# Delta rule's output with tokens on the partitions, its squares summed by ScalarE, scaled per token, then turned; finer signals in attention; halves of two splits moved

**Profiler page.** How to read it: one execution, slowest core, us unless ns; L and a number is a source line. 1 busy time by engine, 2 the same in 40 slices (tenths; PEclk the granted TensorE clock), 3 DMA queues, 4 the chain that set the end, 5 groups by cost and what they waited for, 6 DMA issues and landing times.

```text
span 986.3 us, 19444 instructions
## 1 busy us (share of the span) xinstructions
PE 976.1 (99%) x8172; PEld 958.1 (97%) x8172; DVE 621.7 (63%) x619; ACT 475.8 (48%) x528; POOL 86.0 (9%) x76
## 2 busy tenths in 40 slices
PE   9999999999999999999999999999999999999997
PEld 8999999999999999999999999999999999999996
DVE  6755555799955576555557755555789477555554
ACT  7643434656543464343446544434647374434343
POOL 0210101000000011010100210101002102100000
PEclk9999999999999999999999999999999999999999
DMA  9775656454432366656565656566551255656551
GB/s 296 230 236 176 207 176 209 133 171 129 129 129 86 108 192 215 212 172 211 172 211 171 207 177 213 170 213 204 170 171 47 84 177 186 227 179 203 180 191 43
DMA packets 136325, 172.84 MB, mean 175 GB/s; under 512 B 4325, under 2 KB 123866, under 8 KB 136282
## 3 DMA queue, kind: packets, MB, share of 16 engines
q1 hardware_dynamic: 135808, 171.63, 54.1%
q10 hardware_dynamic: 474, 0.58, 0.2%
HBM read 171.15 MB, written 1.05 MB: 175 GB/s over the span
## 4 chain that ended last, share of the span: by engine, by line
PE 95%; DVE 2%; ACT 1%; issue 1%; POOL 0%; POOLq 0%; ACTq 0%; DVEq 0%
PE bank L365 26%; PE bank L370 26%; PE bank L366 26%; PE bank L735 6%; PE bank L1546 3%; PE bank L975 1%; PE bank L962 1%; PE bank L1606 1%; DVE w_lo L336 1%; PE bank L2113 1%; PE bank L951 0%; PE bank L1622 0%; PE bank L1610 0%; ACT work L1729 0%; PE bank L1636 0%
## 5 line engine op out<-in xcount | busy, mean ns | idle before, releaser
L336 DVE TENSOR_TENSOR w_lo<-raw,w_hi 128x2048 fp32r<-128x2048 f32 x152 | 349.7, 2301 | 174.2 <-ACT w_hi L322 174.1
L365 PE MATMUL bank<-h_hi_rest,w_hi 128*128 128x256 f32 x1428 | 393.3, 278 | 0.6 <-DVE h_lo_rest L507 0.6
L366 PE MATMUL bank<-h_lo_rest,w_hi 128*128 128x256 f32 x1428 | 392.0, 277 | 0.0
L370 PE MATMUL bank<-h_hi_rest,w_lo 128*128 128x256 f32 x1428 | 384.2, 277 | 0.0
L322 ACT ACTIVATE w_hi<-raw 128x2048 fp32r<-128x2048 f32 x159 | 303.4, 1909 | 151.0 <-PE bank L370 143.9
L365 PEld LDWEIGHTS bank<-h_hi_rest,w_hi 128*128 128x128 f32 x1428 | 268.1, 188 | 1.3 <-DVE h_lo_rest L507 0.8
L366 PEld LDWEIGHTS bank<-h_lo_rest,w_hi 128*128 128x128 f32 x1428 | 268.1, 188 | 0.0
L370 PEld LDWEIGHTS bank<-h_hi_rest,w_lo 128*128 128x128 f32 x1428 | 263.5, 188 | 0.1
L365 PE MATMUL bank<-act_hi,w_hi 128*128 128x256 f32 x480 | 132.5, 276 | 0.0
L366 PE MATMUL bank<-act_lo,w_hi 128*128 128x256 f32 x480 | 132.5, 276 | 0.0
L370 PE MATMUL bank<-act_hi,w_lo 128*128 128x256 f32 x480 | 132.5, 276 | 0.0
(11 more groups left out here) (285 smaller groups left out, 1243.2 us busy)
## 6 DMA issues: line engine op xcount, KB each, us to landing
raw<-in_ffn_w_up SPq DMA_DIRECT2D x44, 1024.0 KB, 5.3
raw<-in_ffn_w_down SPq DMA_DIRECT2D x44, 1024.0 KB, 4.8
raw<-in_ffn_w_gate SPq DMA_DIRECT2D x43, 1024.0 KB, 5.3
raw<-in_hyb_w_in SPq DMA_DIRECT2D x14, 1024.0 KB, 5.4
raw<-in_swa_w_qkv SPq DMA_DIRECT2D x6, 1024.0 KB, 5.0
raw<-in_hyb_w_out SPq DMA_DIRECT2D x4, 1024.0 KB, 5.1
raw<-in_swa_w_o SPq DMA_DIRECT2D x4, 1024.0 KB, 5.2
out<-work SPq DMA_DIRECT2D x4, 256.0 KB, 2.1
```

The lines of the kernel that those rows point to most:

```text
L336: nc.vector.tensor_tensor(w_lo[slot(ch)][:], raw[:, slot(ch), :], w_hi[slot(ch)][:].bitcast(F32), ALU.subtract).then_inc(lo_split, 1)
L365: nc.tensor.matmul(out_ap, w_hi[s][:, wcols], mv_hi, start=start, stop=False, skip_group_check=True)
L366: i = nc.tensor.matmul(out_ap, w_hi[s][:, wcols], mv_lo, start=False, stop=False, skip_group_check=True)
L370: return nc.tensor.matmul(out_ap, w_lo[s][:, wcols], mv_hi, start=False, stop=stop, skip_group_check=True)
```

**Starting point.**

| what | value |
|---|---|
| median of 3 runs | 988.01 us (987.76 to 988.63) |
| the profiled execution's own time | 988.23 us |
| its span in the profile | 986.3 us |
| TensorE (PE) busy | 976.1 us, 99% of the span |
| VectorE (DVE) busy | 621.7 us, 63% |
| ScalarE (ACT) busy | 475.8 us, 48% |
| GpSimd (POOL) busy | 86.0 us, 9% |
| mean granted clock of TensorE | 0.999 |
| the 16 DMA engines' packets, queue q1 | 54.1% of the span |

**Task.**

```python
for li in range(DEPTH):
    x = x + 0.5 * swiglu(rmsnorm(x, ffn1_norm[li]), ...)
    h = rmsnorm(x, mix_norm[li])
    if li % 2 == 0:
        x = x + hybrid_gdn_shortconv(h, ...)
    else:
        x = x + sliding_window_attention(h, ...)
    x = x + 0.5 * swiglu(rmsnorm(x, ffn2_norm[li]), ...)
return rmsnorm(x, final_norm)
...
# the end of hybrid_gdn_shortconv
q = l2norm(q.reshape(b_, t_, GDN_HEADS, GDN_HEAD_DIM))
...
o = gated_delta_chunked(q, k, v, beta, g)
o = o * lax.rsqrt(jnp.mean(o * o, axis=-1, keepdims=True) + RMS_EPS)
o = (o * out_norm.astype(jnp.float32) * jax.nn.silu(zf)).reshape(b_, t_, GDN_VAL)
y_sc = sc_b * causal_dwconv(sc_c * sc_h, sc_conv_w)
return jnp.concatenate([o, y_sc], axis=-1) @ w_out
...
# the core of sliding_window_attention
s = jnp.einsum("bnqhgd,bnkhd->bnhgqk", qb, kb) * (d ** -0.5)
s = jnp.where(valid[None, :, None, None], s, -jnp.inf)
mx = jnp.maximum(jnp.max(s, axis=-1, keepdims=True), sink)
e = jnp.exp(s - mx)
p = e / (jnp.sum(e, axis=-1, keepdims=True) + jnp.exp(sink - mx))
o = jnp.einsum("bnhgqk,bnkhd->bnqhgd", p, vb)
```

**Patch.** The delta rule's output is computed with the tokens on the partitions instead of the head's channels: the operands of its products change places. The sum of its squares over the channels, which TensorE formed with a column of ones, is accumulated by ScalarE while it squares, one instruction for each head; VectorE joins it with the sums of q's squares, scales the output per token, and TensorE turns it with four transposes for each half of the tokens. The diagonal matrices and TensorE's products with ones that spread the factors over the channels, and the multiplication behind them, go. One mask of the inverse ("left1", the mask for level 2) is made before VectorE's split of a weight chunk instead of behind it. In attention the signals for scores, for transposed probabilities and for their copies are given bank by bank, and the last transpose of q stands ahead of the probabilities of group 1. In the two norms that follow a mixer, the low split of the first weight chunk is done in two halves by rows, one before the last pair and one behind it.

```diff
@@ -410,8 +410,8 @@
                         pe.wait_ge(pairs_ready[0], pairs_ready[1] + kt // 2 + 1)
                     for ft in range(HG):
                         step(kt, ft, kt + ft == 0, False, 0)
-                pe.wait_ge(lo_split, number(ch) + 1)
                 for half in range(2):
+                    pe.wait_ge(*(rows if rows is not None and half == 0 else (lo_split, number(ch) + 1)))
                     for ft in range(HG):
                         for kt in range(half * KT // 2, (half + 1) * KT // 2):
                             last = step(kt, ft, False, kt == KT - 1, 1)
@@ -513,7 +513,7 @@
             for j in range(PAIRS):
                 if early_split is not None and j == PAIRS - 1:
-                    split_lo(dve, (early_split[0] + 1, 0))
+                    split_lo_half(dve, (early_split[0] + 1, 0), 0, True, row_half_split)
                 dve.wait_ge(*ready[j])
                 pair = xT[:, 2 * j:2 * j + 2, :].rearrange("p a b -> p (a b)")
                 if bias is None:
@@ -529,6 +529,8 @@
                 if j:
                     norm_lo(dve, n, j - 1)
             norm_lo(dve, n, PAIRS - 1)
+            if early_split is not None:
+                split_lo_half(dve, (early_split[0] + 1, 0), 1, True, row_half_split)
         def norm_sum(dve, n):
@@ -746,7 +748,9 @@
...
                 last.then_inc(w_used, 1)
-            column_chunk(pe, (c0, 0), GATE, h_hi, h_lo, (h_ready, PAIRS * n))
+            mixed = n > 0 and stages[n - 1][0] != "ffn"
+            column_chunk(pe, (c0, 0), GATE, h_hi, h_lo, (h_ready, PAIRS * n),
+                         rows=(row_half_split, 1 + n // 3) if mixed else None)
             if f == 0:
...
@@ -890,7 +894,7 @@
                     (8, 0): ["left3"], (8, 1): ["right3"], (9, 0): ["left4"], (9, 1): ["right4"],
                     (10, 0): ["left5"], (10, 1): ["right5"], (11, 0): ["last_left", "v_turn"],
                     (11, 1): ["last_right", "k_turn"], (12, 0): ["attention", "solve0"],
-                    (12, 1): ["state", "out0"], (13, 0): ["correction", "o_sum0"], (13, 1): ["solve1"]}
+                    (12, 1): ["state", "out0"], (13, 0): ["correction"], (13, 1): ["solve1"]}
         def hyb_tensor_phase(pe, name):
             mm = nc.tensor.matmul
...
                 for b in range(TB):
                     for h in range(HEADS):
                         n = b * HEADS + h
-                        mm(AUX2[:, n:n + 1], tokens(kq_sq, b, h), o_par[:, 1:2], start=(n == 0), stop=False,
-                           skip_group_check=True)
+                        i = mm(AUX2[:, n:n + 1], tokens(kq_sq, b, h), o_par[:, 1:2], start=True, stop=True)
+                i.then_inc(q_summed, 1)
             if name == "attention":
                 pe.wait_ge(v_scaled, 1)
...
@@ -1032,7 +1036,7 @@
             if name == "out0":
                 pe.wait_ge(pairs_masked, 2)
                 for h in range(HEADS):
-                    i = mm(head(ACC[2], h), one(y_tok, 0, h), one(attn, 0, h), start=True, stop=True)
+                    i = mm(head(ACC[2], h), one(attn, 0, h), one(y_tok, 0, h), start=True, stop=True)
                 i.then_inc(o_ready, 1)
             if name == "correction":
                 pe.wait_ge(state_ready, 1)
...
@@ -1043,7 +1047,7 @@
                 pe.wait_ge(qg_ready, 1)
                 for h in range(HEADS):
-                    mm(head(ACC[3], h), head(state, h), head(qg_t, h), start=(h == 0), stop=False,
+                    mm(head(ACC[3], h), head(qg_t, h), head(state, h), start=(h == 0), stop=False,
                        skip_group_check=True)
                 pe.wait_ge(rhs_ready, 1)
                 for h in range(HEADS):
@@ -1052,27 +1056,16 @@
             if name == "out1":
                 pe.wait_ge(y_copied, 2)
                 for h in range(HEADS):
-                    i = mm(head(ACC[3], h), one(y_tok, 1, h), one(attn, 1, h), start=False, stop=True,
+                    i = mm(head(ACC[3], h), one(attn, 1, h), one(y_tok, 1, h), start=False, stop=True,
                            skip_group_check=True)
                 i.then_inc(o_ready, 1)
-            if name[:5] == "o_sum":
-
-                b = int(name[5:])
-                pe.wait_ge(o_squared, b + 1)
-                if b:
-                    pe.wait_ge(o_scaled, b)
+            if name[:6] == "o_turn":
+
+                b = int(name[6:])
+                pe.wait_ge(o_normalised, b + 1)
                 for h in range(HEADS):
-                    n = b * HEADS + h
-                    i = mm(AUX2[:, n:n + 1], sq[:, 2 + b, h * P:(h + 1) * P], o_par[:, 0:1], start=False, stop=True,
-                           skip_group_check=True)
-                i.then_inc(o_summed, 1)
-            if name[:5] == "o_row":
-                b = int(name[5:])
-                pe.wait_ge(o_diagonal, b + 1)
-                if b:
-                    pe.wait_ge(o_final, b)
-                mm(AUX[:], ones[:], o_diag[:, b * 512:(b + 1) * 512], start=True, stop=True) \
-                  .then_inc(o_rows_ready, 1)
+                    i = nc.tensor.transpose(head((AUX, AUX2)[b], h), one(o_rows, b, h), ident)
+                i.then_inc(o_turned, 1)
         def hyb_vector_phase(dve, name):
             v = nc.vector
...
                                                scalar=tiny[:, T_NEGC, n:n + 1], in1=one(rhs, 1, h),
                                                op0=ALU.mult, op1=ALU.add)
                 i.then_inc(rhs_ready, 1)
+                dve.wait_ge(q_summed, 1)
+                v.tensor_scalar(ty(T_Y), AUX2[:, 0:NS], EPS * DK * 1e-6, None, ALU.add).then_inc(vector_step, 1)
+                dve.wait_ge(vector_step, next(steps))
+                o_scale(dve, 0)
+
+        def o_scale(dve, b):
+
+            o = slice(b * HEADS, (b + 1) * HEADS)
+            dve.wait_ge(o_squared, b + 1)
+            nc.vector.scalar_tensor_tensor(out=tiny[:, T_OS, o], in0=tiny[:, T_X, o], scalar=1.0 / DK,
+                                           in1=tiny[:, T_Y, o], op0=ALU.mult, op1=ALU.add).then_inc(o_scaled, 1)
         def hyb_scalar_phase(act_e, name):
             a = nc.scalar.activation
@@ -1253,7 +1257,11 @@
             if name in ("out0", "out1"):
                 b = int(name[3:])
                 act_e.wait_ge(o_ready, b + 1)
-                a(sq[:, 2 + b, :], ACC[2 + b][:], ACT.Square).then_inc(o_squared, 1)
+                for h in range(HEADS):
+                    n = b * HEADS + h
+                    i = a(head(sq[:, 2 + b, :], h), head(ACC[2 + b], h), ACT.Square,
+                          accum_out=tiny[:, T_X, n:n + 1])
+                i.then_inc(o_squared, 1)
         def hyb_pool(pool):
...
             conv_tiles, head_tiles = [4, 5, 6, 7], [0, 1, 2, 3]
             out_part(0, conv_tiles, [0], True)
             hyb_tensor_phase(pe, "out1")
+            hyb_tensor_phase(pe, "o_turn0")
             out_part(0, conv_tiles, [1], False)
-            hyb_tensor_phase(pe, "o_sum1")
             out_part(1, conv_tiles, [0], True)
-            hyb_tensor_phase(pe, "o_row0")
             out_part(1, conv_tiles, [1], False)
-            hyb_tensor_phase(pe, "o_row1")
+            hyb_tensor_phase(pe, "o_turn1")
             out_part(2, conv_tiles, [0], True)
             out_part(2, conv_tiles, [1], False)
...
@@ -1384,9 +1391,15 @@
                     else:
                         i.then_inc(done, 1)
+            def o_normalise(b):
+                dve.wait_ge(o_rooted, b + 1)
+                v.tensor_tensor(by_pair(o_rows, b), bank_pair(ACC[2 + b]), spread(ty(T_RO), b), ALU.mult) \
+                  .then_inc(o_normalised, 1)
+
             for m in range(HYB_IN):
                 for x in HYB_PLAN.get((m, 0), []):
-                    hyb_vector_phase(dve, x)
+                    if x != "left1":
+                        hyb_vector_phase(dve, x)
                 if m == 4:
                     split_lo(dve, (c + 3 + RING, 0))
...
                     v.tensor_tensor(m_lo[:, 4:8, :].rearrange("p a b -> p (a b)"), y_sc,
                                     m_hi[:, 4:8, :].rearrange("p a b -> p (a b)").bitcast(F32),
                                     ALU.subtract).then_inc(conv_split, 1)
+                if m == 5:
+                    hyb_vector_phase(dve, "left1")
+                if m == HYB_IN - 1:
+                    o_normalise(0)
                 if m not in (0, 2, 3, 4):
...
-            def o_scale(b):
-
-                o = b * HEADS
-                dve.wait_ge(o_summed, b + 1)
-                v.tensor_scalar(tiny[:, T_OS, o:o + HEADS], AUX2[:, o:o + HEADS], EPS * DK * 1e-6, None, ALU.add) \
-                  .then_inc(o_scaled, 1)
-
-            def o_spread(b):
-                dve.wait_ge(o_rooted, b + 1)
-                v.tensor_tensor(by_pair(o_diag, b), table(K_IDENT, HEADS), spread(ty(T_RO), b), ALU.mult) \
-                  .then_inc(o_diagonal, 1)
-
             def o_gate(b):
                 dve.wait_ge(z_silu, 2)
```

(81 more changed lines are left out.)

**Estimate beforehand.** TensorE, busy for 99% of the span, was taken to set the time. Work and waits removed, 2.4 + 1.2 + 0.8 + 0.6 = 5.0 us, gave a forecast of 983.1 us, between 981.3 and 985.6 us.

**Outcome.** New time over old: 0.995, so faster.

The changed kernel takes 984.23 us (median of six executions, 982.53 to 985.04) against 988.20 us before: 3.97 us less by the medians; the ratio is 0.995 with a 95% interval of 0.9937 to 0.9963. The profiled execution took 983.84 us with a span of 981.9 us, 4.4 us less than the span of before. Three of the six executions have a mean granted clock of 0.997 or 0.998 and take 984.62 us or more, three have 0.999 or 1.0 and take 983.84 us or less; the last two experiments are about that.

A forecast was written before the change was run, and what follows sets the result against it.

The forecast's parts named there:

- Products out 3.3 us, transposes in 0.9 us, net 2.4 us: Delta rule's output on TensorE: four product groups removed, 3.30 us, two transpose groups added, 0.88 us; net 2.4 us less.
- the longer chain behind the delta rule's output, with 0.4 us to spare: After the second transposes: chain ends about 0.4 us before TensorE wants it; a stall up to a microsecond possible.
- The second level's mask, 0.8 us: Second level of the inverse: mask made ahead of the 2.29 us split is in time, removing TensorE's 0.8 us wait.
- The last scores of attention, 1.2 us: Last attention group: scores waited 1.2 us for copies of the probabilities; q turned first and bank signals remove nearly all.
- The norm behind attention, 0.6 us: Last pair of the norm behind attention: halving the 2.20 us split frees 1.1 us, more than TensorE's 0.6 us wait.

The follow-up runs named there:

- the last two experiments: Changed kernel with the level 2 mask put back behind the weight split: 984.20 us; kernel before with only that mask moved: 987.05 us against 987.95 us.

**Why the prediction was right.**

The changed kernel takes 984.23 us where 983.1 us was predicted, and 988.20 us before. **The main cause is TensorE's time in the delta rule's output, 2.5 us of the 5.2 us that the changed stretches are shorter by in the traces.** TensorE is busy for 99% of the span and runs its program in order, and the rewrite takes four groups of products out of that order (two that summed squares, two that spread the factors) and puts two groups of transposes in. That part alone, on the kernel before, gave 985.17 us against 988.23 us, and idle products put back in the old places made the changed kernel 3.66 us slower by the medians, 3.15 us by the lowest executions. The rest comes from three waits that the change removes: by points that both traces have, 1.0 us at the inverse's second level, 1.0 us in attention and 0.8 us in the norm behind it. The profiled execution itself started 0.8 us late.

1. *Products out 3.3 us, transposes in 0.9 us, net 2.4 us.* The mechanism was right; the net was right by luck (2.44 us for the part alone), because three errors cancel. First, the removed products held TensorE longer than their rows in the chain of waits said: by the starts of the matmuls on either side, less two usual steps, the two sums cost 0.89 and 0.90 us and the two spreading products 0.87 us each, 3.53 us. Second, a new wait took 0.7 us back (the next point). Third, behind the last inserted group TensorE ran at another pace, which nobody had foreseen: sixteen matmuls at the end of the mixer took 1.81 us instead of 1.89 us, and the work from the last inserted group up to them, some 130 matmuls, 14.5 us instead of 15.1 us. 3.5 - 0.9 - 0.7 + 0.6 = 2.5 us.

2. *What could eat the gain: the longer chain behind the delta rule's output, with 0.4 us to spare.* The risk was looked for at the wrong half, behind the second transposes. That chain ended in time: no wait stands before the output's head tiles. It was the first half's four squares, 1.0 us on ScalarE in place of one square of 0.6 us, that delayed a copy of the convolution's high halves, and with it VectorE's low halves, a weight split and the correction; TensorE also came 0.9 us earlier to that place, since a group of products ahead of it was gone. The second solve then waited 0.5 us. Either cause removed is enough to end the wait: with the squares moved behind that copy it disappeared and the stretch was 0.7 us shorter, and with idle products put back ahead of it, it was gone as well. The chain was hidden before because TensorE was late; taking work from TensorE brought it out.

3. *The second level's mask, 0.8 us.* The wait went and the trace gained 1.0 us there. In the medians of five and six executions it brought nothing: with the mask put back the median was 984.20 us against 984.23 us. The lowest executions do show it, 983.55 us against 982.53 us. In half of the changed kernel's executions the mean granted clock was 0.997 or 0.998, and they took 1.8 us more than the other half on average; with the mask back none had it. Over all runs with the new output of the delta rule and no idle products, five of ten executions with the mask moved have such a clock, and none of eleven with the mask at its old place. But on the kernel before the same move alone gave 987.05 us against 987.95 us, a gain that the interval does not set apart from none, and three of its eleven executions lay 1.1 us or more above the others, against three of fifteen of the kernel before. Of the eight profiled executions two show the fall near 297 us, both of kernels with the moved mask; the three others with it moved, the changed kernel's own among them, do not. So that the clock takes this gain back in the changed kernel is likely, but not shown, nor that the move causes the falls.

4. *The last scores of attention, 1.2 us.* The whole wait went, and the scores' start moved by 1.5 us against their own stage. But TensorE now reached an output chunk 0.5 us before VectorE had its low half, and waited there (the split ends at 765.01 us, the product starts at 765.12 us). Net 1.0 us. The step left out was to ask who comes next on the engine that was not sped up.

5. *The norm behind attention, 0.6 us.* It gave 0.8 us; the halved split was enough, as the sum had it.

The point is 1.1 us too low, inside the range of 981.3 to 985.6 us. The sum of the traces, 5.2 us, is near the predicted 5.0 us, and the three executions without a lowered mean clock took 982.53, 982.65 and 983.84 us. The other three, at 984.62 us and more, lift the median; where they lost their time no trace shows, since none of them was profiled. The lowest executions of all that were timed differ by 987.58 - 982.53 = 5.05 us.

**What to carry to other kernels.**

Where one engine fills the span, price a change by what it takes out of that engine's order, and read the price from the starts of the neighbours on either side, not from the row's own time. Then ask at each shortened place which other engine's chain ended just behind the old work, because that one is the next wait. Here 0.7 us behind the delta rule's squares and 0.5 us at an output chunk of attention went to two chains that had been hidden by less than a microsecond. A longer instruction on a lightly used engine (ScalarE 48% busy) still costs when something short stands behind it in that engine's order.

**What the hardware showed that was not expected.**

TensorE's granted clock fell to half (0.50, the lower of the two levels, 1.2 GHz) for about 3 us near 297 us in two of eight profiled executions, with no gap in TensorE's work ahead of it: only 64-column products, transposes and one-column sums. It cost 1.6 to 1.7 us each time. The same products stand there in the six other traces, which keep 1.00, so they do not bring the fall by themselves; what else it takes is open. The Trainium skill's page "TensorE: Matmul & The Clock Gate" (section "What's actually happening") says that the clock has two levels and follows how busy the engine has been; the two traces agree with the two levels: in windows of 0.25 us both show 1.00 before, 0.50 for about 3 us and 1.00 behind, apart from a window at each edge.

The same stream of 256-column matmuls ran at two paces at a granted clock of 1.00: sixteen in 1.81 us (113 ns each) or in 1.88 to 1.89 us (118 ns each). Behind the delta rule's output the slower pace was seen in all four kernels whose last inserted group was a product with 512 columns, the idle one included, and the faster one in the four where it was four transposes. The kind of group does not decide it, though: behind the first such group the same traces have it the other way round, 118 ns behind the changed kernel's first transposes (319.7 to 323.4 us) and 113 ns behind the first 512-column product of the kernel before (323.9 to 325.0 us). What does decide is not shown. The section "Back-to-back issue gap" of the Trainium skill's page "TensorE: Matmul & The Clock Gate" has a formula for the gap of matmuls at the full clock, weight loads not counted, which for 256 columns gives an estimate of 109 ns; both measured paces lie above it.
